# A hybrid encoder layer on eight cores: own stage with earlier queries, two gate banks, maxima ahead of the gate, and the second query tile on GpSimd

## The diff under test

- On the loading queue, the second half of FB is loaded one place earlier (before the store of the last foreign slot's values), the first half of Q ahead of the store of that slot's keys, and the first half of AQ ahead of the store of the own values.
- ScalarE takes the first sigmoids ahead of the rounding of the second half of FB, and the first logarithms ahead of that of Q. `silu` of the recurrence queries is one activation, where it was a sigmoid and a VectorE product; so is `silu` of the gate. The squares of the attention queries move from VectorE to ScalarE. Roots and sums are taken tile by tile.
- VectorE takes the decays ahead of the remainders of Q, and the product of the own keys ahead of the last foreign slot's turned keys. It prepares the first query tile between the joins of the states.
- TensorE spreads the own rows' scale inside the second FF half, and computes the attention queries tile by tile. The gate has one bank for each token tile (`ps_kv`, `ps_v[0]`); the first halves of its columns stay in the own stage, the second halves are computed between the first maxima in the attention stage.
- VectorE takes eight maxima ahead of the sums of squares of the recurrence, where it took six behind the gate.
- GpSimd scales and rotates the second query tile ahead of the wait for the gate's columns and its constants; it did so after them.
- Some buffers change their place in memory; declarations of semaphores are left out below.

```diff
-    q_sq = flat(r_neg[0]).rearrange("p (t h c) -> p t h c", t=OT, c=DH)
+    q_sq = flat(q).rearrange("p (t h c) -> p t h c", t=OT, c=DH)
+
+    def per_head(t, first, width):
+        return flat(t)[:, first * AH * DH:first * AH * DH + AH * width].rearrange("p (h c) -> p h c", c=width)
+
+    q_prep0 = {**q_prep, "scaled": per_head(r_neg[1], 0, DH), "rotated": per_head(r_neg[1], 1, DH),
+               "work": [flat(r_neg[0])[:, w * AH * DH // 2:(w + 1) * AH * DH // 2].rearrange("p (h c) -> p h c", c=DH // 2) for w in range(4)]}
...
+    def gate_bank(t):
+        return (ps_kv, ps_v[0])[t]
+
+    def silu_gate(act, t):
+        act.wait_ge(g_done, t + 1)
+        nc.scalar.activation(gate[:, t, :], gate_bank(t)[:, :], ACT.Silu, scale=own_rstd(t)).then_inc(g_ready, 1)
+
+    def gate_half(pe, half, t):
+
+        if half == 0:
+            if t == 0:
+                pe.wait_ge(masked, 1)
+            else:
+                pe.wait_ge(q_squared, 1)
+        wait_weights(pe, G0 + half)
+        hi, lo = set_hi[(G0 + half) % BUFFERS], set_lo[(G0 + half) % BUFFERS]
+        t_hi, t_lo = hT[SLOTS % 2]
+        toks = slice(t * P, (t + 1) * P)
+        last = split_products(nc, gate_bank(t)[:, half * HALF:(half + 1) * HALF], (lambda k: t_hi[:, k, toks], lambda k: t_lo[:, k, toks]),
+                              (lambda k: hi[:, k, :], lambda k: lo[:, k, :]), KD)
+        if half == 1:
+            last.then_inc(g_done, 1)
...
+            if j == SLOTS - 1:
+                for i in half_chunks(FB0 + 1):
+                    load_chunk(i)
             store_values(j)
         load_rope(SLOTS)
-        for i in half_chunks(FB0 + 1):
+        for i in half_chunks(Q0):
             load_chunk(i)
         store_keys(SLOTS - 1)
-        for n in (Q0, Q0 + 1):
+        for n in (Q0 + 1, AQ0):
             for i in half_chunks(n):
                 load_chunk(i)
         store_values(SLOTS)
-        for n in (AQ0, AQ0 + 1):
-            for i in half_chunks(n):
-                load_chunk(i)
+        for i in half_chunks(AQ0 + 1):
+            load_chunk(i)
         store_keys(SLOTS)
...
+        def silu_queries(pair):
+
+            act.wait_ge(q_z, pair + 1)
+            part = slice(2 * pair, 2 * pair + 2)
+            nc.scalar.activation(q[:, part, :], q[:, part, :], ACT.Silu).then_inc(q_ready, 1)
+
+        def take_queries(t):
+
+            if t == 0:
+                act.wait_ge(aq_first, 1)
+            else:
+                act.wait_ge(own_done, after_unit(AQ0 + 1))
+            product = ps_v[t][:, :].rearrange("p (h c) -> p h c", c=DH)
+            nc.scalar.activation(queries[:, t, :, :], product, ACT.Copy, scale=own_rstd(t)).then_inc(aq_ready, 1)
+            act.wait_ge(q_in_ready, 2)
+            nc.scalar.activation(q_sq[:, t, :, :], product, ACT.Square, scale=own_rstd(t)).then_inc(q_squared, 1)
+
+        def query_roots(t):
+            act.wait_ge(q_summed, t + 1)
+            nc.scalar.activation(q_root[:, t, :], q_total[:, t, :], ACT.Sqrt, bias=eps[:, :], scale=1.0 / DH).then_inc(q_rooted, 1)
+
+        own_sigmoids(0, 0)
         round_half(FB0 + 1)
-        own_sigmoids(0, 0)
         own_sigmoids(0, 1)
+        own_logarithms(0)
         take_turned_keys(SLOTS - 1)
         round_half(Q0)
-        own_logarithms(0)
         own_exponentials(0)
         for t in range(OT):
             take_values(SLOTS, t)
@@ -711,33 +764,24 @@
         own_sigmoids(1, 0)
         round_half(Q0 + 1)
         own_sigmoids(1, 1)
-        round_half(AQ0)
         take_turned_keys(SLOTS)
         own_logarithms(1)
+        round_half(AQ0)
         round_half(AQ0 + 1)
         own_exponentials(1)
         for pair in range(2):
-
-            act.wait_ge(q_z, pair + 1)
-            part = slice(2 * pair, 2 * pair + 2)
-            nc.scalar.activation(r_b[1][:, part, :], q[:, part, :], ACT.Sigmoid).then_inc(q_act, 1)
+            silu_queries(pair)
         take_own_keys(0)
         round_half(G0)
-        act.wait_ge(q_ready, 2)
         take_own_keys(1)
+        take_queries(0)
+        query_roots(0)
+        scale_states(0)
         round_half(G0 + 1)
-        scale_states(0)
-        act.wait_ge(own_done, after_unit(AQ0 + 1))
-        for t in range(OT):
-            nc.scalar.activation(queries[:, t, :, :], ps_v[t][:, :].rearrange("p (h c) -> p h c", c=DH), ACT.Copy,
-                                 scale=own_rstd(t)).then_inc(aq_ready, 1)
+        take_queries(1)
         scale_states(1)
-        act.wait_ge(q_sums, 2)
-        nc.scalar.activation(q_root[:, :, :], q_total[:, :, :], ACT.Sqrt, bias=eps[:, :], scale=1.0 / DH).then_inc(q_rooted, 1)
+        query_roots(1)
         scale_states(2)
-        for t in range(OT):
-            act.wait_ge(g_done, t + 1)
-            nc.scalar.activation(gate[:, t, :], ps_kv[:, :], ACT.Sigmoid, scale=own_rstd(t)).then_inc(g_sig, 1)
...
+        def query_inputs(pair):
+            dve.wait_ge(own_done, after_unit(Q0 + pair))
+            divided(q[:, 2 * pair:2 * pair + 2, :], pair).then_inc(q_z, 1)
+
+        def queries_in(d):
+            dve.wait_ge(q_ready, 2)
+            dve.wait_ge(exps, 3 * d + 1)
+            nc.vector.tensor_mul(flat(r_pos[d]), flat(q), flat(r_pos[d])).then_inc(q_in_ready, 1)
+
+        def sum_queries(t):
+            dve.wait_ge(q_squared, t + 1)
+            nc.vector.tensor_reduce(q_total[:, t, :], q_sq[:, t, :, :], AX.X, ALU.add).then_inc(q_summed, 1)
+
+        def invert_queries(t):
+            dve.wait_ge(q_rooted, t + 1)
+            nc.vector.reciprocal(q_rstd[:, t, :], q_root[:, t, :]).then_inc(q_inverted, 1)
+
         own_gate_inputs(0, 0)
         own_gate_inputs(0, 1)
         remainders(FB0 + 1)
-        remainders(Q0)
         dve.wait_ge(r_const, 1)
         decays(0)
+        remainders(Q0)
+        keys_in(0)
         take_keys(SLOTS - 1)
-        keys_in(0)
         take_kv(SLOTS)
         add_states(SLOTS - 1)
         prepare_keys(SLOTS)
@@ -965,23 +1026,17 @@
         own_gate_inputs(1, 0)
         remainders(Q0 + 1)
         own_gate_inputs(1, 1)
+        decays(1)
         remainders(AQ0)
-        decays(1)
+        remainders(AQ0 + 1)
         for pair in range(2):
-            dve.wait_ge(own_done, after_unit(Q0 + pair))
-            divided(q[:, 2 * pair:2 * pair + 2, :], pair).then_inc(q_z, 1)
-            if pair == 0:
-                remainders(AQ0 + 1)
+            query_inputs(pair)
         keys_in(1)
-        for pair in range(2):
-            part = q[:, 2 * pair:2 * pair + 2, :]
-            dve.wait_ge(q_act, pair + 1)
-            nc.vector.tensor_mul(part, part, r_b[1][:, 2 * pair:2 * pair + 2, :]).then_inc(q_ready, 1)
-        dve.wait_ge(q_ready, 2)
         for d in range(2):
-            nc.vector.tensor_mul(flat(r_pos[d]), flat(q), flat(r_pos[d])).then_inc(q_in_ready, 1)
+            queries_in(d)
         first_state(1)
-        remainders(G0)
+        sum_queries(0)
+        join_states(0)
         dve.wait_ge(r_const, 2 + 2 * CPT)
         for d in range(2):
             dve.wait_ge(scored, d + 1)
@@ -990,25 +1045,20 @@
                                       bank[:, :].rearrange("p (a c) -> p a c", c=CHUNK)).then_inc(masked, 1)
         dve.wait_ge(masked, 2)
         nc.vector.tensor_add(scores[0], scores[0], scores[1]).then_inc(masked, 1)
-        join_states(0)
+        remainders(G0)
+        invert_queries(0)
+        dve.wait_ge(q_inverted, 1)
+        dve.wait_ge(q_prep["here"], 64)
+        dve.wait_ge(aq_ready, 1)
+        scale_queries(dve, nc, q_prep0, queries, 0)
+        join_states(1)
+        rotate_queries(dve, nc, q_prep0, 0)
+        dve.wait_ge(own_done, after_unit(AQ0 + 1))
+        split_queries_now(dve, nc, q_prep0, 0)
         remainders(G0 + 1)
-        join_states(1)
-        dve.wait_ge(aq_ready, OT)
-        nc.vector.tensor_mul(q_sq, queries[:, :, :, :], queries[:, :, :, :]).then_inc(q_sums, 1)
-        dve.wait_ge(q_sums, 1)
-        nc.vector.tensor_reduce(q_total[:, :, :], q_sq, AX.X, ALU.add).then_inc(q_sums, 1)
+        sum_queries(1)
+        invert_queries(1)
         join_states(2)
-        dve.wait_ge(q_rooted, 1)
-        nc.vector.reciprocal(q_rstd[:, :, :], q_root[:, :, :]).then_inc(q_sums, 1)
-        dve.wait_ge(q_sums, 3)
-        dve.wait_ge(q_prep["here"], 64)
-        scale_queries(dve, nc, q_prep, queries, 0)
-        rotate_queries(dve, nc, q_prep, 0)
-        split_queries_now(dve, nc, q_prep, 0)
-        for t in range(OT):
-            dve.wait_ge(g_sig, t + 1)
-            nc.vector.scalar_tensor_tensor(out=gate[:, t, :], in0=ps_kv[:, :], scalar=own_rstd(t), in1=gate[:, t, :],
-                                           op0=ALU.mult, op1=ALU.mult).then_inc(g_ready, 1)
...
         def rest_of_slot(j):
-            spread_rstd(j)
+            if j < SLOTS:
+                spread_rstd(j)
...
+                if n == FF0 + 1 and half == 1:
+                    spread_rstd(SLOTS)
...
-        def gate_of(t):
-
-            if t == 0:
```

(87 more changed lines are left out.)

## What the kernel has to compute

```python
h = _rmsnorm(x, norm1_w[l])
u = jnp.einsum('bld,de->ble', h, w_in[l])
u_q, u_ff, u_fb, u_i, u_g, a_q, a_k, a_v = jnp.split(u, splits, axis=-1)
o_hg = _hgrn2_group(u_q, u_ff, u_fb, u_i, u_g, lb_all[0, l], lb_all[1, l], hg_norm_w[l])
o_att = _attention_group(a_q, a_k, a_v, q_norm_w[l], k_norm_w[l], att_norm_w[l])
mix = jnp.concatenate([o_hg, o_att], axis=-1)
x = x + jnp.einsum('ble,ed->bld', mix, w_out[l])
h2 = _rmsnorm(x, norm2_w[l])
gate, up = jnp.split(jnp.einsum('bld,df->blf', h2, w_gate_up[l]), 2, axis=-1)
x = x + jnp.einsum('blf,fd->bld', jax.nn.silu(gate) * up, w_down[l])
return _rmsnorm(x, final_norm_w)
```

## Where the time went without the edit

| | |
|---|---|
| time, median of 3 runs | 720.73 us (717.51 to 729.39) |
| profiled execution | 721.07 us; span of its slowest core 719.1 us, of all cores 705.3 to 719.1 us |
| TensorE (PE) busy | 668.0 us, 93% |
| VectorE (DVE), ScalarE (ACT), GpSimd (POOL) busy | 408.5, 388.1, 260.1 us |
| chain that ended last | PE 68%, DVE 14%, ACT 7%, DMA 6%, issue 3% |
| PE busy in 260 to 280, 280 to 300, 300 to 320 us | 20.00, 11.13, 20.00 us |
| PE busy in 320 to 340, 340 to 360, 360 to 380, 380 to 400 us | 19.45, 14.69, 17.56, 12.62 us |
| granted PE clock in 360 to 380 and 380 to 400 us | 0.85 and 0.74 of full |

### One profiled run, no edit

How to read it: one execution, slowest core, us unless ns; L and a number is a source line. 1 busy time by engine, 2 the same in 40 slices (tenths; PEclk the granted TensorE clock), 3 DMA queues, 4 the chain that set the end, 5 groups by cost and what they waited for, 6 DMA issues and landing times.

```text
span 719.1 us, 10701 instructions; the slowest of 8 cores (705.3 to 719.1 us)
## 1 busy us (share of the span) xinstructions
PE 668.0 (93%) x4280; PEld 604.8 (84%) x4280; DVE 408.5 (57%) x586; ACT 388.1 (54%) x534; POOL 260.1 (36%) x151
## 2 busy tenths in 40 slices
PE   8878999999999999599786899999899999999995
PEld 7777899999999898499674688878699999999994
DVE  4548656375676682659726788854663333333334
ACT  5566646264857563567602688794463333333432
POOL 3226033045547273000046121110445555555550
PEclk9867888888999999799988699999999999999998
DMA  7971224052626313256332111106256665665621
GB/s 204 229 242 58 77 74 148 4 195 74 216 80 218 98 76 109 89 157 206 135 84 78 58 30 31 58 1 211 82 153 200 186 194 178 185 195 178 190 73 60
DMA packets 32849, 91.96 MB, mean 128 GB/s; under 512 B 6368, under 2 KB 12640, under 8 KB 31456
## 3 DMA queue, kind: packets, MB, share of 16 engines
q1 hardware_dynamic: 32800, 91.28, 40.8%
HBM read 85.99 MB, written 5.28 MB: 127 GB/s over the span
## 4 chain that ended last, share of the span: by engine, by line
PE 68%; DVE 14%; ACT 7%; DMA 6%; issue 3%; SPq 1%; POOL 1%; DVEq 0%; ACTq 0%
PE ps_gu L81 6%; PE ps_gu L83 6%; PE ps_gu L82 6%; PE ps_pv L1500 4%; PE ps_value L81 3%; PE ps_value L82 3%; PE ps_value L83 3%; PE ps_y L2074 3%; PE ps_y L2075 3%; PE ps_y L2076 3%; DVE log_decay L809 2%; PE ps_max L1478 2%; PE ps_gate L83 2%; PE ps_gate L82 2%; PE ps_gate L81 2%
## 5 line engine op out<-in xcount | busy, mean ns | idle before, releaser
L1896 POOL TENSOR_TENSOR gu_lo<-w_chunk,gu_hi 128x1024 fp32r<-128x1024 f32 x44 | 107.4, 2461 | 87.9 <-ACT gu_hi L1907 87.9
L81 PE MATMUL ps_gu<-hT_hi,gu_hi 128*128 128x256 f32 x352 | 99.7, 283 | 0.3 <-POOL gu_lo L1896 0.3
L83 PE MATMUL ps_gu<-hT_hi,gu_lo 128*128 128x256 f32 x352 | 99.5, 283 | 0.0
L82 PE MATMUL ps_gu<-hT_lo,gu_hi 128*128 128x256 f32 x352 | 98.7, 280 | 0.0
L81 PE MATMUL ps_gate<-hT_hi,w_half_hi 128*128 128x256 f32 x288 | 85.4, 297 | 4.3 <-DVE hT_lo L791 4.3
L82 PE MATMUL ps_gate<-hT_lo,w_half_hi 128*128 128x256 f32 x288 | 84.8, 294 | 0.0
L83 PE MATMUL ps_gate<-hT_hi,w_half_lo 128*128 128x256 f32 x288 | 84.7, 294 | 0.0
L473 POOL TENSOR_TENSOR w_half_lo<-w_raw,w_half_hi 128x1024 fp32r<-128x1024 f32 x18 | 45.5, 2547 | 84.7 <-ACT w_half_hi L551 84.7
L82 PEld LDWEIGHTS ps_gu<-hT_lo,gu_hi 128*128 128x128 f32 x352 | 66.9, 190 | 0.9
L81 PEld LDWEIGHTS ps_gu<-hT_hi,gu_hi 128*128 128x128 f32 x352 | 66.1, 188 | 1.7 <-issue 0.9
L83 PEld LDWEIGHTS ps_gu<-hT_hi,gu_lo 128*128 128x128 f32 x352 | 65.9, 187 | 0.0
(11 more groups left out here) (287 smaller groups left out, 1789.8 us busy)
## 6 DMA issues: line engine op xcount, KB each, us to landing
w_chunk<-in_w_gate_up SPq DMA_DIRECT2D x44, 512.0 KB, 4.6
w_raw<-in_w_halves SPq DMA_DIRECT2D x32, 512.0 KB, 7.0
w_chunk<-in_w_down SPq DMA_DIRECT2D x22, 512.0 KB, 3.6
x_row<-in_x_slots SPq DMA_DIRECT2D x16, 512.0 KB, 4.9
xT<-in_xT_slots SPq DMA_DIRECT2D x6, 1024.0 KB, 8.4
w_out_raw<-in_w_out SPq DMA_DIRECT2D x8, 512.0 KB, 3.7
v_split_scratch<-v_stage SPq DMA_DIRECT2D x8, 260.0 KB, 2.1
v_split<-v_split_scratch SPq DMA_DIRECT2D x1, 2080.0 KB, 17.0
```

Of the source, the lines that this page charges most:

```text
L81: nc.tensor.matmul(out, s_hi(k), m_hi(k), start=(k == 0), stop=False)
L82: nc.tensor.matmul(out, s_hi(k), m_lo(k), start=False, stop=False)
L83: last = nc.tensor.matmul(out, s_lo(k), m_hi(k), start=False, stop=(k == steps - 1))
L1896: nc.gpsimd.tensor_sub(lo, raw[i % RING][:, :], f32(hi)).then_inc(lo_pool, 1)
```

## Forecast, written ahead of the run

TensorE was taken to bound the changed stage, losing time in three named waits. Gains of 7.5 + 6.8 + 3 + 4 less 3.5 made about 18 us, kept as 16: 704.5 us, range 697 to 714.

## Timing with the edit

Change in run time: -3.5%.

The kernel takes 695.61 us (median of 4 runs, 688.65 to 727.51), beside 719.12 us for the kernel before (4 runs, 717.09 to 729.39): the ratio of the two is 0.965, with a 95% interval of 0.955 to 0.975. The 727.51 us of the kernel after come from an execution in which the cores of one die ran at a granted clock of 0.87 to 0.90, and the ratio leaves that execution out, as it does the one of 729.39 us. The profiled execution took 694.82 us, with spans of 680.0 to 693.1 us.

A forecast was written before the change was run, and what follows sets the result against it.

The forecast's parts named there:

- the first wait: TensorE before the last contribution to the edge states, 8.9 us until VectorE's copy of turned keys; 7 to 8 us off.
- The second wait: TensorE's 6.8 us wait for the gate's bank, claimed to go wholly with the second bank.
- The maxima and the end of the stage: TensorE's 7.3 us wait in the maxima, partly filled by later gate halves: 3 us; earlier eighth maximum, stage end: 4.
- Given back: Added table loads on ScalarE, both query weight halves needed before the scores, last gate half's late rounding: 3 to 4 us.
- a way to the other side: Dense stage: new TensorE waits for query weights and ScalarE, GpSimd's rotation slowing VectorE's; only 6 us left, at 715.

The follow-up runs named there:

- the first part of the change alone: The kernel before with only earlier loads, sigmoids and logarithms ahead of roundings, and decays ahead of remainders; fastest execution 703.11 us, beside 714.41.

## Looking back

### Why the prediction was wrong

The kernel fell from 719.12 to 695.61 us, by 23.5 us in these medians and by 25 by the ratio of 0.965; the prediction gave 704.5 us with a range of 697 to 714, from a sum of 18 us cut to 16. The main cause of the outcome is the one it named: TensorE's waits between the slots and the attention pipeline were removed. Its idle time there went from 24.8 us to 6.1, as medians of the eight cores. The step that failed is the sum itself, which counted a microsecond of wait as a microsecond of time. It left out that TensorE worked at half clock behind these waits, which was worth a further 6.1 us. The trace before had it to see: a granted clock of 0.50 in the 3.5 us behind the first wait, and of 0.87 over the 65 us from the first own scores to the attention pipeline.

- **The clock, left out: 6.1 us.** In the medians of the cores, 14.3 us of TensorE's work between the slots and the attention pipeline ran at a granted clock of 0.5 before, and 2.1 us after; half of the difference is 6.1 us. That it is the clock and not the order was shown by filling the old waits of the kernel before with idle transposes: with TensorE's order kept and 92 instructions more, the 65.0 us from the first own scores to the attention pipeline fell to 60.6, at a clock of 1.00 for 0.87. The 2.5 us of clock behind the first wait were filled only in part, so they rest on the kernel with the first part of the change alone (below) and on two cores of the filled kernel, where the work behind that wait ran at full clock. The Trainium skill, in "TensorE: Matmul & The Clock Gate", section "Terms", puts the penalty of throttled time at that time multiplied by the share of pulses left out, which is a half at this level. By that rule, an estimate, the 9.4 us in which TensorE was busy at half clock in those 65 us cost 4.7, and the filled kernel shows 4.4; taken over all the time at that level, waits included, it gives 8.4 us on core 6 (0.13 of 64.84), which is too much.
- **The first wait, 7.5 us taken: right in kind, 9.1 measured.** The prediction said that loads, sigmoids and logarithms put earlier would bring VectorE's copy of the turned keys, which TensorE awaits before its last contribution to the edge states, 7 to 8 us forward. With this part of the change alone the wait went wholly. The next 35 us of work, up to the first own scores, fell by 1.7 us, as 2.4 us of clock were gained and 0.7 us of new waiting came: about 11 us of the whole.
- **The second wait, 6.8 us: right in size, wrong in cause.** The prediction said that TensorE's wait for the gate's bank goes with the second gate bank. With one bank and TensorE's order left alone, and only the gate's silu taken by ScalarE in place of VectorE's product (the first tile's ahead of one scaling of the states), it went as well, and the 65.0 us from the first own scores to the attention pipeline fell by 9.0 us (the kernel by a ratio of 0.983). The product had stood behind the whole first query tile in VectorE's queue. The second bank is not for nothing: with it taken from the changed kernel 4.4 us came back, 1.2 of them a wait for the bank, and the rest longer waits for weights, turned queries and maxima, and half clock. That left 55.9 us, beside 56.0 with the silu alone: the new order of the gate and the maxima paid only with the second bank.
- **The maxima and the end of the stage, 3 + 4 us: too much.** Of the idle time between the first own scores and the attention pipeline, 8.7 us were left with the silu alone and 5.7 after the whole change, so 3.0 us went. In time, with six maxima ahead of the sums of squares and TensorE's old order there, 4.6 us came back: 3.6 of idle time, the rest from half clock.
- **Given back, 3.5 us: did not come.** More table loads were charged, but ScalarE has 12 of them between the slots and the attention pipeline in both traces. Both query halves ahead of the scores gave one wait of 0.4 us. The last gate half, charged for its late rounding, stands in no wait of TensorE. GpSimd's rotation, named as a way to the other side, changed nothing: put back behind its constants, it left the same stretch at 51.5 us.

9.0 us with the silu alone and 4.6 with the order of the maxima are 13.6, and the stretch before the attention pipeline fell by 13.5. They were measured on different kernels, so this is an agreement and not a proof that they add. Set beside the prediction's 7.5 + 6.8 + 7 - 3.5, cut by a further 2 for caution, the traces have 9.1 + 6.8 + 3.0 - 0.2 of idle time and 6.1 of clock. That the predicted waits, 17.8 us before the cut, come so near the measured 18.7 is luck in part: too much at the maxima and charges that did not come nearly cancel.

### What to carry to other kernels

Where TensorE bounds a stage, look at the granted clock behind each of its long waits: the price of a wait is its length and half of the busy time at clock 0.5 that follows. Ask who else stands in the queue of the engine that releases a buffer before adding a second buffer; here moving one product to another engine removed a wait of 6.8 us with the one bank kept. Then test the second buffer under the new order too: there it was worth 4.4 us. Cut the time into stretches at instructions that both kernels have, and compare idle time and clock in each: over eight cores each stretch agreed within 4 us, mostly within 3, where the times of one kernel scattered by 8 or more.

### What the runs showed of the hardware

The same 16 matmuls of the last contribution took a median of 421 ns each right behind the 8.9 us wait, at a granted clock of 0.50 (300.0 to 303.5 us), and 275 ns after the change, at 1.00 (288.8 to 291 us). Answers for the tile, core 6 before and core 1 after (duration min/median/max):

```profile
L1107 PE MATMUL ps_state<-v_tokens,k_tokens x16: 421/421/581, 300.0 to 303.3; 128*128 128x128 f32 x16
```

```profile
L1157 PE MATMUL ps_state<-v_tokens,k_tokens x16: 270/275/276, 288.8 to 290.5; 128*128 128x128 f32 x16
```

VectorE's maximum over four elements in each partition took 1.97 us where 0.17 is usual, and not by chance. In the kernel before it was long on six cores and short on cores 3 and 4. Core 0 (VectorE, then GpSimd), 378 to 404 us, and core 3:

```profile
390.54 1.98 DVE L1693 TENSOR_TENSOR q_twice_lo<-half_max 128x4 f32<-128x4 f32 x1
```

```profile
390.13 4.67 POOL L1410 TENSOR_TENSOR w_out_lo<-w_out_raw,w_out_hi 128x1024 fp32r<-128x1024 f32 x2
```

```profile
384.83 0.17 DVE L1693 TENSOR_TENSOR q_twice_lo<-half_max 128x4 f32<-128x4 f32 x1
```

```profile
384.91 4.66 POOL L1410 TENSOR_TENSOR w_out_lo<-w_out_raw,w_out_hi 128x1024 fp32r<-128x1024 f32 x2
```

Where GpSimd's subtraction had started first, VectorE's instruction ended at 392.52 us, about when the first of the two (half of 4.67 us) ended at 392.47; where VectorE was 0.08 us ahead, it was not held. Cores 3 and 4 took 63.4 us from the first own scores to the attention pipeline and the others 64.8 to 65.4. By the Trainium skill, "SBUF — State Buffer", section "SBUF: two separate sides", a VectorE instruction with two inputs in SBUF and a GpSimd instruction that reads SBUF share a port pair that whichever starts first holds for its whole instruction. These rows agree with that. After the change the maximum comes ahead of that subtraction and takes 0.17 us; with six maxima put back it took 1.91 again. That the lock sets the 1.5 to 2 us between the cores was not tried by itself.
